# A linear recurrence beside projections: GpSimd's half of the weight split queued one filler piece later

**Profiler page.** The page is one execution under the profiler, slowest core; times in us unless marked ns, Lnnn a source line. Parts: engine busy times, 40 slices in busy tenths (PEclk is TensorE's granted clock), DMA queues, the critical chain, the costliest instruction groups (busy, mean ns, idle before and its releaser), DMA issues.

```text
span 3927.6 us, 58887 instructions
## 1 busy us (share of the span) xinstructions
PE 3580.3 (91%) x24258; PEld 2968.2 (76%) x24258; DVE 1463.1 (37%) x2838; ACT 1445.4 (37%) x2532; POOL 1374.4 (35%) x1196
## 2 busy tenths in 40 slices
PE   8989999999989999988789878999997878779999
PEld 7867888897767888866567677888885667677887
DVE  3424432234334422343455754111124346642113
ACT  4345333234344422333444443212123345543222
POOL 3312444444224444411044332322322215434443
PEclk9999999999989999988889889999998989889999
DMA  3133222222232232210022421212121101112231
GB/s 119 58 113 108 97 97 87 96 91 71 86 129 97 78 106 97 86 61 28 6 84 76 143 96 33 73 57 67 62 65 39 55 14 50 44 55 80 92 96 65
DMA packets 308621, 300.17 MB, mean 76 GB/s; under 512 B 6730, under 2 KB 306052, under 8 KB 308100
## 3 DMA queue, kind: packets, MB, share of 16 engines
q1 hardware_dynamic: 307876, 296.15, 23.5%
q10 hardware_dynamic: 480, 0.26, 0.0%
HBM read 292.19 MB, written 2.10 MB: 75 GB/s over the span
## 4 chain that ended last, share of the span: by engine, by line
PE 72%; DVE 8%; ACT 8%; POOL 5%; issue 3%; DMA 3%; SPq 1%; DVEq 0%; ACTq 0%; POOLq 0%
PE banks L708 21%; PE banks L710 20%; PE banks L709 20%; POOL w_lo L546 4%; ACT b_p L186 1%; ACT w_hi L186 1%; PE banks L2541 1%; ACT b_u L186 1%; ACT a_t L186 1%; DMA w_raw<-w_in 1%; ACT banks L186 1%; PE banks L1452 1%; PE banks L2355 1%; PE banks L1584 1%; DVE b_total L874 1%
## 5 line engine op out<-in xcount | busy, mean ns | idle before, releaser
L546 POOL TENSOR_TENSOR w_lo<-w_raw,w_hi 128x512 fp32r<-128x512 f32 (+1 forms) x912 | 1099.1, 1236 | 2085.3 <-ACT w_hi L186 2085.3
L708 PE MATMUL banks<-b_h,w_hi 128*128 128x512 f32 (+1 forms) x1728 | 623.5, 361 | 10.1 <-DVE b_h L2209 6.3
L709 PE MATMUL banks<-b_h,w_hi 128*128 128x512 f32 (+1 forms) x1728 | 610.1, 353 | 0.0
L710 PE MATMUL banks<-b_h,w_lo 128*128 128x512 f32 (+1 forms) x1728 | 606.7, 351 | 0.0
L186 ACT ACTIVATE w_hi<-w_raw 128x1024 fp32r<-128x1024 f32 (+1 forms) x472 | 420.7, 940 | 361.7 <-PE banks L710 279.4
L708 PE MATMUL banks<-a_h,w_hi 128*128 128x512 f32 (+1 forms) x1312 | 513.2, 391 | 5.8 <-POOL w_lo L546 5.8
L710 PE MATMUL banks<-a_h,w_lo 128*128 128x512 f32 (+1 forms) x1312 | 501.6, 382 | 0.0
L709 PE MATMUL banks<-a_h,w_hi 128*128 128x512 f32 (+1 forms) x1312 | 499.4, 381 | 0.0
L708 PEld LDWEIGHTS banks<-b_h,w_hi 128*128 128x128 f32 x1728 | 333.4, 193 | 64.5 <-ACT b_h L186 13.5
L710 PEld LDWEIGHTS banks<-b_h,w_lo 128*128 128x128 f32 x1728 | 333.8, 193 | 47.5
L709 PEld LDWEIGHTS banks<-b_h,w_hi 128*128 128x128 f32 x1728 | 333.7, 193 | 46.9 <-issue 1.6
(11 more groups left out here) (348 smaller groups left out, 6551.9 us busy)
## 6 DMA issues: line engine op xcount, KB each, us to landing
w_raw<-w_in SPq DMA_DIRECT2D x52, 1024.0 KB, 5.1
w_raw<-w_mod SPq DMA_DIRECT2D x48, 1024.0 KB, 5.2
w_raw<-w_up SPq DMA_DIRECT2D x44, 1024.0 KB, 5.1
w_raw<-w_ffn_in SPq DMA_DIRECT2D x40, 1024.0 KB, 5.1
w_raw<-w_down SPq DMA_DIRECT2D x16, 1024.0 KB, 5.2
w_raw<-w_in SPq DMA_DIRECT2D x32, 512.0 KB, 3.7
w_raw<-w_ffn_out SPq DMA_DIRECT2D x16, 768.0 KB, 4.7
w_raw<-w_ffn_out SPq DMA_DIRECT2D x16, 640.0 KB, 4.4
```

Source lines behind the costliest of these rows:

```text
L546: pool.engine.tensor_tensor(slab.home[1][:, flat], k.raw[slab.n % 2][:, flat], slab.home[0][:, flat].bitcast(F32), ALU.subtract).then_inc( ...
L708: nc.tensor.matmul(out, w_hi, x_hi, start=first, stop=False)
L709: nc.tensor.matmul(out, w_hi, x_lo, start=False, stop=False)
L710: return nc.tensor.matmul(out, w_lo, x_hi, start=False, stop=last)
```

**Old kernel.**

- time, median of 3 runs: 3940.16 us (3934.35 to 3940.51)
- profiled execution, its own time: 3928.91 us
- its span: 3927.6 us
- TensorE matmul busy: 3580.3 us (91%)
- VectorE / ScalarE / GpSimd busy: 1463.1 / 1445.4 / 1374.4 us
- chain that ended last, by engine: PE 72%, DVE 8%, ACT 8%, POOL 5%, issue 3%, DMA 3%

**Reference program.**

```python
def gla_chunkwise(q, k, v, log_f, s0):
    """S_t = diag(f_t) S_{t-1} + k_t^T v_t ; o_t = q_t S_t  (per head), chunkwise."""
    def step(state, inp):
        qi, ki, vi, gi = inp
        bcum = jnp.cumsum(gi, axis=2)
        o_inter = jnp.einsum('bhtk,bhkv->bhtv', qi * jnp.exp(bcum), state)
        rel = bcum[:, :, :, None, :] - bcum[:, :, None, :, :]
        decay = jnp.exp(jnp.where(incl, rel, -jnp.inf))
        scores = jnp.einsum('bhtk,bhsk,bhtsk->bhts', qi, ki, decay)
        o_intra = jnp.einsum('bhts,bhsv->bhtv', scores, vi)
        ...

def mixer(hl, hc, w_in, ...):
    pl = split_projection(hl @ w_in)      # q, v, g, forward and backward gates, ...
    pc = split_projection(hc @ w_in)
    ...
    oc_f, st_f = hgrn2_scan(q_c, v_c, pc[3], lb_f, s0, False)
    oc_b, st_b = hgrn2_scan(q_c, v_c, pc[4], lb_b, s0, True)
    ol_f, _ = hgrn2_scan(q_l, v_l, pl[3], lb_f, st_f, False)
    ol_b, _ = hgrn2_scan(q_l, v_l, pl[4], lb_b, st_b, True)
```

**Change tried.** In the recurrence's projections `Prepare` becomes two steps: `PrepareHigh` (load and ScalarE) stays where it was, and `PrepareLow` (GpSimd) goes to the front of the following piece. In the loop over levels, the steps of `begin` and `end` now all stand ahead of the level's own, where their second parts used to stand behind it; and the level's steps are drawn up after them, so that banks and work buffers are given out in that order too.

```diff
+PrepareHigh = namedtuple("PrepareHigh", "n")
+PrepareLow = namedtuple("PrepareLow", "n")
...
         pieces = chain_of(self.part(hc, name) for name in names if name != "v" or hc % 2 == 0)
+        low = []
         while True:
-            late = self.late_gates()
+            late, low = low + self.late_gates(), []
             piece = next(pieces, None)
             if piece is None:
                 break
-            yield type(piece)(late + piece)
+            low = [PrepareLow(step.n) for step in piece if isinstance(step, Prepare)]
+            yield type(piece)(late + [PrepareHigh(step.n) if isinstance(step, Prepare) else step for step in piece])
...
-        for step, piece in enumerate(pipeline([(u, lv) for u in units for lv in range(LEVELS)], stages)):
+        levels = pipeline([(u, lv) for u in units for lv in range(LEVELS)], stages)
+        for step in range(len(units) * LEVELS + len(stages) - 1):
...
             front, back = advance(under_way)
-            yield front
-            yield piece
-            yield back
+            yield front + back
+            yield next(levels)
...
 SCALAR = {
     Prepare: scalar_prepare,
+    PrepareHigh: scalar_prepare,
...
 GPSIMD = {
     Prepare: gpsimd_prepare,
+    PrepareLow: gpsimd_prepare,
...
 SYNC = {
     Prepare: sync_prepare,
+    PrepareHigh: sync_prepare,
```

**Predicted.** The prediction took TensorE as the engine to keep fed in the two recurrences, idle there for 41 and 61 us. About 8 us back in each, 16 us together, gave 3924 us, between 3895 and 3955.

**Outcome.** Change in run time: +0.55%.

The kernel after the change took 3960.55 us (3956.16 to 3962.69, 4 runs) against 3939.04 us for the kernel before (4 runs): ratio 1.0055, 95% interval 1.0038 to 1.0073. It became slower, by about 21 us, where 16 us less had been forecast, and outside the range.

What follows compares the result with a forecast made beforehand.

Steps and rivals of the forecast that it cites:

- The low halves: Both recurrences: low halves one piece later let key gaps pass, winning back about 8 us of TensorE's idle time in each.
- its strongest way to the other side: Both recurrences: second parts ahead of the level make VectorE and TensorE wait for ScalarE; near 3970 us; slower, chance 0.22.

**Why the prediction was wrong.**

**The main cause.** The kernel became slower because the change also moved the steps of the neighbouring units (the end of the last, the beginning of the next) ahead of the level's own steps in two queues, VectorE's and TensorE's, whose steps run strictly in order. With everything else of the change kept and only those steps put behind the level again, the kernel took 0.9984 of the time before (0.9972 to 0.9996), instead of 1.0055. The move costs in each of two queues by itself: with VectorE's steps alone ahead the ratio is 1.0105, with TensorE's alone 1.0054, with the copies alone 0.998. The two do not add: VectorE's alone lose more than the whole change. The order in which banks and buffers were given out stayed as changed in all of these.

**The mechanism, in numbers.** The steps that were moved ahead wait for ScalarE (or for VectorE) in the same step of the pipeline. VectorE now waits 34.1 us for ScalarE before the head outputs instead of 14.1, and TensorE's matmuls 30.5 us before the transposes of the end instead of 15.2 (63.2 instead of 31.8 us if its weight loads, which wait at the same time, are counted too). Behind them stands the level's work, which had been ready earlier: in one place of the first recurrence VectorE waited 5.02 us, spent 5.2 us on a head output and a floor, and only then made the queries and gaps that ScalarE had been waiting for. So ScalarE's waits for VectorE's query gaps in that recurrence rose from 58.0 to 116.1 us, and the two recurrences grew by 19.8 and 15.7 us. Either way the same wait grows: it is 127.5 us with VectorE's steps alone ahead, and 86.4 us with TensorE's alone, where VectorE stands for late scores before its masks (62.2 us instead of 8.3 over both recurrences) and its query gaps come behind those masks.

Of these 35.5 us together, 22 are idle time of TensorE and 13 the same matmuls at a lower mean granted clock (0.88 to 0.83 in the second recurrence). With the steps put behind the level again, both are gone: the two recurrences take 545.4 us, 453.5 of them busy, against 551.7 and 452.5 before and 587.2 and 465.7 after the change. The lower clock came with the waiting; what lowers it no run separates.

The Trainium skill ("Trainium Architecture — The Big Picture", Inside one NeuronCore) says that each engine has its own stream of instructions and meets the others only through semaphores. The trace agrees: queries of 0.60 us, whose exponential was done at 2111.34 us, stood until 2121.16 us behind a head output that had waited 5.02 us.

**The low halves: right in direction, the size in part luck.** The prediction held that a low half which GpSimd takes up one piece later lets the next key gap pass, and is still in time for TensorE; it gave 16 us, half of TensorE's 16.7 us before the scores of the first recurrence and as much again in the second. Alone, that part made the kernel faster by 0.33%, about 13 us of 3934.51 (0.9967; 0.9954 to 0.9981). ScalarE's wait for GpSimd's key gaps in the first recurrence fell from 53.5 to 28.0 us, and in neither recurrence does TensorE stand idle before a matmul on a low half. But the wait on which the sum rested hardly moved: the scores of the first recurrence still stood 15.9 us. In the profile of that kernel the first recurrence, from the first keys to the last head output, is as long as before (315.5 against 315.9 us), and the second is shorter by 6.6 us (235.8 to 229.2). That is one profile of each kernel, so the shares are rough; that the total came near the forecast is luck. In the first, what ScalarE no longer waits for GpSimd it partly waits for VectorE: 69.3 us there instead of 58.0. Nor had ScalarE mostly made the high half meanwhile: GpSimd still stood 72.9 us for high halves there, instead of 84.2.

**The step that failed: the order was left out of the sum.** The prediction named the mechanism that decided the case, the neighbours' steps ahead of the level, on both engines, but as its strongest way to the other side, with a chance of 0.22 for slower. Its sum counted the low halves alone. The order alone, with the low halves as before, measured 1.0103 (1.0087 to 1.0119), about 40 us, three times the 13 us that the low halves gave. The trace of the kernel before held the rows for a better weight. VectorE was busy for 189 of 296 us in the first recurrence, and ScalarE waited 55.7 us for its query gaps, as much as the 53.5 us for GpSimd's key gaps on which the whole sum rested. The activation needs both halves, so what delays either delays it; the prediction looked at one of the two.

**The price of that rival was also worded wrongly.** It said 2 us for half of some 50 levels in each recurrence, which is 100 us for two recurrences; the 3970 us beside it go with 50 us for both together. The run with the order alone lost 37 to 40 us for both together, at 3971.13 us.

**The theories on the way.** That VectorE's queue alone made the loss was a reading of the two traces, and it was not so: with VectorE's steps put back and TensorE's and the copies left ahead the ratio stayed at 1.0052, and the other way round at 1.0077. A cause that is sufficient in either of two queues is not seen by taking it out of one. It showed when each group was put ahead alone.

**What stays open.** Why both queues together (1.0055) lose less than VectorE's alone (1.0105) is seen only in part. In the profile with VectorE's steps alone ahead the two recurrences take 601.8 us (the columns are the stretch, its length, the busy time of TensorE, its weight loads, VectorE, ScalarE and GpSimd, the granted clock, and the DMA):

```profile
1983.60:2323.40 339.80, 277.80 (x4112) 228.91 (x4112) 200.01 (x382) 143.21 (x236) 128.87 (x124) 0.85 0.33 106
3246.10:3508.10 262.00, 198.10 (x2568) 166.72 (x2568) 160.85 (x313) 118.32 (x222) 113.00 (x124) 0.80 0.13 40
```

That is 14.6 us more than with the whole change, and 10.2 of them are TensorE's busy time on the same matmuls, at a granted clock of 0.85 and 0.80 instead of 0.87 and 0.83; only 4.4 are idle time. The waiting itself mostly moves: with VectorE's steps alone ahead, TensorE stands longer before the level's scores, in idle time for which the profile shows no releaser, and with TensorE's ahead too longer before the transposes. Why the clock was lower is open. Nor is it settled whether the order in which banks and buffers are given out costs anything outside the recurrences: about 0.2% if so.

**What to carry to other kernels.**

When a step waits for several engines, list all that it waits for before pricing the removal of one wait: here ScalarE's activation waited 53.5 us for GpSimd and 55.7 us for VectorE in the first recurrence, and the change shortened the one and doubled the other. In an in-order queue put first what is ready and what others wait for, and a step that waits for its neighbour in the same round last; a few lines of reordering cost about 40 us here, while the intended part gained 13. Test a change of two parts as two changes, and where a cause may act in several queues, put it into each alone as well as taking it out of each.

**What the runs showed of the hardware.**

A head output of the same shape took longer with a low half of GpSimd running beside it. The view of its line after the change has as smallest, median and largest of one, in ns:

```profile
L3380 DVE SCALAR_TENSOR_TENSOR b_y<-b_y,vectors,b_u x4: 1018/1018/1729, 2115.3 to 2321.7; 128x768 f32<-128x768 f32 x4
```

The one of 1729 ns began at 2115.33 us, while GpSimd was at four subtractions for a low half:

```profile
2112.46 5.74 POOL L548 TENSOR_TENSOR w_lo<-w_raw,w_hi 128x512 fp32r<-128x512 f32 x4 [1.99 <-ACT w_hi L186]
```

The other three of this recurrence ran beside no instruction of GpSimd. Before the change the first of the four took 1.75 us, beside a low half as well, so the change did not move this cost.

The Trainium skill ("SBUF — State Buffer", SBUF: two separate sides) says that a VectorE instruction with two inputs in SBUF and a GpSimd instruction that reads SBUF share a port pair, and that the second to come is blocked until the first is through. The row agrees in direction, 1.73 us instead of 1.02 us. So does the other order, in the trace before: a head output that began at 2187.25 us took 1.02 us, and the key gap that GpSimd began beside it at 2187.89 us took 1.24 us, where one of that shape elsewhere in the same trace (2037.14 us) took 0.91 us. What this is worth in the whole time no run here shows.
